# The residual gate moved from the final sum of a mixture of experts into each expert job, and from ScalarE's copy to a VectorE multiply

## The chip, the core and the metric

One core of one Trainium2 chip runs the whole program. Its engines are TensorE (PE in the profile, its weight loads PEld), VectorE (DVE), ScalarE (ACT), GpSimd (POOL) and SyncE (SP), which here only issues DMAs. The metric is the device time of one execution in microseconds, as the median over runs.

## What is computed

Two layers of a transformer over 1024 latent tokens and 256 context tokens, D = 1024. The second half of each layer is a mixture of experts: 4 groups of 8 experts, each token picks the best group and then two experts in it.

```python
h2 = modulate(rms_norm(x), mod[:, 3], mod[:, 4])
...
a = lax.ragged_dot(xs, w_gate, sizes)
u = lax.ragged_dot(xs, w_up, sizes)
y = lax.ragged_dot(jax.nn.silu(a) * u, w_down, sizes)
y = y * w.reshape(-1)[order][:, None].astype(y.dtype)
...
x = x + mod[:, 5] * f[: n * length].reshape(n, length, d)
ctx = ctx + cmod[5] * f[n * length:].reshape(n, c_len, d)
```

`mod[:, 5]` is a row of 1024 numbers that gates the result of the experts: one row for latent tokens, another one for context tokens. Layer 0 has both kinds of token (10 tiles of 128 tokens); layer 1 only latent ones (8 tiles), and context tokens are left out of its experts.

## The kernel before

`stage_experts` (L1824) is a layer's second half: routing, then `run_experts` (L2206), then `combine` (L2537).

**Jobs.** The rows that want an expert are dealt in tiles of 128; a tile with its expert is a job. There are 73 jobs over both layers (35 in layer 0, 38 in layer 1), in a hardware loop whose first and last turn are written apart (`each_job`, L2254). A job multiplies 128 rows by three weight matrices in float32 split in a high and a low part: ScalarE writes the high part (a cast), VectorE the difference, and TensorE makes three products of the parts. The weights of a job come in six DMAs of 1 MB from HBM (gate, up and down, two halves each), into one buffer for each half. A buffer is free again when its low part is made; SP then issues the load for the next job (L2279 to L2291), in the fixed order gate, up, down.

**Who does what in turn g.**
- PE (L2513): gate products of job g, up products of g, transposes of the rows of g+1, down products of g-1, transposes of the hidden rows of g (L2529). Down products (L2498) wait for the low parts of w_down: half 0 by DVE, half 1 by POOL.
- DVE (L2454): low parts of w_gate of g+1, hidden rows of g (L2461), low part of the rows of g+1 (L2451), low parts of w_up of g+1, low part of the transposed hidden rows of g (L2466), low part of half 0 of w_down of g. All low parts of weights are L2446, in `split`.
- ACT (L2358): silu of g (L2362), high parts of w_gate of g+1, of the rows, of w_up (L2342, L2348), then `result(g - 1)`: a copy of the down products out of PSUM (L2354) and its store to the scratch tensor ye (L2356); then the high part of the hidden rows (L2370) and of w_down.
- POOL: gathers the rows of g+2 (L2308, L2313), then makes the low part of half 1 of w_down of g (L2321, `rest_of_down`).

An instruction between two engines waits on a semaphore; each engine works its own list in order.

**After the jobs** DVE works out for every token in which two rows of ye its results lie, and with what weights (`result_rows`, `weights`). SP has loaded the two gate rows (L2293) and the tiles of the residual stream x1 meanwhile.

**combine.** For each tile, POOL gathers two tiles of results by index (L2551). ACT multiplies the first by its weight (L2560). DVE adds the second, weighted (L2568), multiplies by the gate row (L2571), adds x1 (L2575), and SP stores the tile (L2582). The next layer reads it; in layer 1 it is the output.

## Time and profile before

| what | value |
|---|---|
| median of 3 runs | 5024.54 us (5024.48 to 5027.9) |
| the profiled execution | 5028.48 us, its span 5026.9 us |
| PE busy | 4544.1 us, 90% of the span |
| DVE busy | 3313.1 us, 66% |
| ACT busy | 2469.6 us, 49% |
| POOL busy | 1190.5 us, 24% |
| expert jobs of layer 0 | about 1935 to 2597 us of the span |
| expert jobs of layer 1 | about 4266 to 4983 us |
| final sums | about 2600 to 2647, and 4986 to 5027 us |

The span runs from the first to the last instruction; the execution is 1.6 us longer than it. Busy shares are averages over very different stages; what bounds a stage is read from that stage alone.

### The profile page before, as it was taken

How to read it: one execution, taken by the hardware profiler on the slowest of the kernel's cores; microseconds unless marked ns; L12 is line 12 of the kernel's file. 1: busy time of each engine (PE TensorE's matmuls, PEld its weight loads, DVE VectorE, ACT ScalarE, POOL GpSimd, SP SyncE). 2: the span in 40 equal slices, each digit the busy share in tenths (PEclk: the TensorE clock that was granted, in tenths of full speed). 3: DMA queues.
4: the chain of work that ended last, by engine and by line, in shares of the span. 5: the costliest groups of instructions: out<-in, count | busy, mean ns of one | idle time of the engine just before them, and what ended most of it. 6: DMA issues, size and time to landing. Idle time of an engine off the chain costs nothing. (4 is left out here: it accounts for less than half of the span.)

```text
span 5026.9 us, 76001 instructions
## 1 busy us (share of the span) xinstructions
PE 4544.1 (90%) x25973; PEld 3776.5 (75%) x25973; DVE 3313.1 (66%) x5284; ACT 2469.6 (49%) x3062; POOL 1190.5 (24%) x921
## 2 busy tenths in 40 slices
PE   6999998888999897999957999999989987999995
PEld 4887877776877875877745878888867866787774
DVE  6653667676766567777777636677756437777776
ACT  3223555564233315777743225555633222777774
POOL 3650004400000013333334620053000001333333
PEclk8999999999999998999988999999999988999998
DMA  5645344264554566999995644253556345999998
GB/s 187 205 120 122 68 88 104 105 156 149 203 203 173 202 212 259 397 397 397 397 359 172 198 113 108 64 132 98 108 199 219 111 162 171 388 397 397 397 397 331
DMA packets 580934, 1089.06 MB, mean 217 GB/s; under 512 B 111780, under 2 KB 265540, under 8 KB 577688
## 3 DMA queue, kind: packets, MB, share of 16 engines
q1 hardware_dynamic: 531088, 919.53, 54.7%
q0 software_dynamic: 36272, 119.42, 6.5%
q10 hardware_dynamic: 13400, 47.85, 2.4%
q8 instruction: 102, 1.67, 0.1%
q14 instruction: 72, 0.59, 0.0%
HBM read 903.25 MB, written 183.43 MB: 216 GB/s over the span
## 5 line engine op out<-in xcount | busy, mean ns | idle before, releaser
L1747 PE MATMUL merge_acc<-ahead_wide,merge_w_split 128*128 128x512 f32 (+1 forms) x2880 | 637.7, 376 | 19.7 <-DMA ahead_wide<-hT 14.7
L1747 PEld LDWEIGHTS merge_acc<-ahead_wide,merge_w_split 128*128 128x128 f32 x2880 | 505.6, 190 | 126.7 <-issue 19.0
L648 PE MATMUL project_proj_acc<-ahead_wide,project_hT 128*128 128x512 f32 x2280 | 558.4, 397 | 2.7 <-DVE ahead_wide L471 1.3
L2446 DVE TENSOR_TENSOR experts_w_gate<-experts_raw_gate,experts_w_gate 128x2048 fp32r<-128x2048 f32 x146 | 362.1, 2485 | 297.2 <-ACT experts_w_gate L2342 297.2
L648 PEld LDWEIGHTS project_proj_acc<-ahead_wide,project_hT 128*128 128x128 f32 x2280 | 423.3, 189 | 93.3 <-DVE project_hT L501 5.4
L2321 POOL TENSOR_TENSOR experts_w_down<-experts_raw_down,experts_w_down 128x2048 fp32r<-128x2048 f32 x73 | 352.1, 4824 | 516.6 <-ACT experts_w_down L2342 516.6
L2493 PE MATMUL experts_gate_acc<-experts_w_gate,experts_rowsT 128*128 128x512 f32 x1752 | 432.3, 403 | 13.0 <-DVE experts_rowsT L2451 6.4
L962 DVE TENSOR_REDUCE attend_stat<-attend_scores 128x1 f32<-128x1280 f32 (+2 forms) x288 | 305.7, 1061 | 207.5 <-PE attend_scores L863 203.9
L2507 PE MATMUL experts_result_acc<-experts_w_down,experts_hiddenT 128*128 128x512 f32 x1752 | 430.1, 401 | 12.2 <-DVE experts_w_down L2446 12.2
L2493 PE MATMUL experts_up_acc<-experts_w_up,experts_rowsT 128*128 128x512 f32 x1752 | 420.6, 395 | 0.0
L2493 PEld LDWEIGHTS experts_gate_acc<-experts_w_gate,experts_rowsT 128*128 128x128 f32 x1752 | 327.1, 190 | 101.6 <-issue 22.1
L2507 PEld LDWEIGHTS experts_result_acc<-experts_w_down,experts_hiddenT 128*128 128x128 f32 x1752 | 327.0, 190 | 86.4 <-issue 12.6
L2493 PEld LDWEIGHTS experts_up_acc<-experts_w_up,experts_rowsT 128*128 128x128 f32 x1752 | 329.2, 188 | 79.6
L900 ACT COPY attend_probsT<-attend_scores 128x1024 f32<-128x1024 f32 (+1 forms) x288 | 216.3, 751 | 341.5 <-PE attend_scores L830 341.5
L2342 ACT CAST experts_w_gate<-experts_raw_gate 128x2048 fp32r<-128x2048 f32 x146 | 278.7, 1912 | 214.3 <-DMA experts_raw_gate<-in_w_exp_gate_dram 194.8
L1266 POOL TENSOR_TENSOR ahead_rows<-ahead_rows,attend_b_stat 128x640 f32<-128x640 f32 (+1 forms) x72 | 122.3, 1699 | 887.8 <-DVE attend_b_stat L1219 887.8
L2446 DVE TENSOR_TENSOR experts_w_up<-experts_raw_up,experts_w_up 128x2048 fp32r<-128x2048 f32 x146 | 327.3, 2284 | 0.7 <-ACT experts_w_up L2342 0.7
L1756 PE MATMUL merge_acc<-merge_yT,merge_w_split 128*128 128x512 f32 (+1 forms) x1440 | 320.0, 372 | 0.0
L2342 ACT CAST experts_w_up<-experts_raw_up 128x2048 fp32r<-128x2048 f32 x146 | 278.5, 1912 | 53.6 <-DMA experts_raw_up<-in_w_exp_up_dram 53.6
L912 ACT ACTIVATE attend_probs<-attend_scores,attend_stat 128x1280 f32<-128x1280 f32 (+2 forms) x288 | 284.7, 988 | 28.0 <-DVE attend_stat L970 13.3
L1610 ACT CAST merge_w_split<-ahead_rows 128x1536 fp32r<-128x1536 f32 x120 | 177.1, 1476 | 237.6 <-DMA ahead_rows<-in_w_merge_dram 129.8
L1756 PEld LDWEIGHTS merge_acc<-merge_yT,merge_w_split 128*128 128x128 f32 x1440 | 251.2, 188 | 52.6
(248 smaller groups left out, 8315.6 us busy)
## 6 DMA issues: line engine op xcount, KB each, us to landing
experts_raw_gate<-in_w_exp_gate_dram SPq DMA_DIRECT2D x146, 1024.0 KB, 14.0
experts_raw_up<-in_w_exp_up_dram SPq DMA_DIRECT2D x146, 1024.0 KB, 12.8
experts_raw_down<-in_w_exp_down_dram SPq DMA_DIRECT2D x146, 1024.0 KB, 11.5
ahead_rows<-in_w_merge_dram SPq DMA_DIRECT2D x120, 768.0 KB, 6.4
merge_mod_w_ada<-in_w_ada_rows_dram POOLq DMA_DIRECT2D x80, 512.0 KB, 3.7
qk<-project_staged SPq DMA_DIRECT2D x74, 512.0 KB, 3.4
ye<-ahead_rows ACTq DMA_DIRECT2D x73, 512.0 KB, 6.3
attend_keys<-qk SPq DMA_DIRECT2D x96, 320.0 KB, 5.7
```

The source lines that it names most:

```text
L648: m = pe.matmul(acc[g % 2][:, :], hT[:, a, q * KP + k, t * P:(t + 1) * P], w_split[n % SLOTS][:, c, k, :], start=(q == 0 and i == 0 and k ...
L900: act.copy(probsT[b][:, 0:n, :], scores[b][:, 0:n * P].rearrange("p (j n) -> p j n", n=P)).then_inc(ca.sem, 1)
L912: act.activation(probs[b][:, 0:sx.n * P], scores[b][:, sx.cols], ACT.Exp, scale=SCORE_SCALE, bias=stat[:, s % 4, 1:2], accum_out=stat[:, s ...
L962: dve.tensor_reduce(stat[:, k, 0:1], scores[b][:, sx.cols], AX.X, ALU.max).then_inc(mx.sem, 1)
L1610: act.copy(w_split[b][:, 0, :, :], w_raw[b][:, :, :]).then_inc(wh.sem, 1)
L1747: m = pe.matmul(acc[:, b, 0:w], w_split[b][:, a, k, :], hT[:, x, k, 0:w], start=(i == 0 and k == 0), stop=(i == 2 and k == KD - 1))
L1756: m = pe.matmul(acc[:, 3 + b, 0:w], w_split[b][:, a, KD + k, :], yT[:, x, b * KB + k, 0:w], start=(i == 0 and k == 0), stop=(i == 2 and k ...
L2321: pool.tensor_tensor(w[DOWN][:, 1, 1, :], raw[DOWN][:, 1, :], w[DOWN][:, 0, 1, :].bitcast(F32), ALU.subtract).then_inc(w_lo_pool.sem, 1)
L2342: act.copy(w[n][:, 0, half, :], raw[n][:, half, :]).then_inc(w_hi[n].sem, 1)
L2446: dve.tensor_tensor(w[n][:, 1, half, :], raw[n][:, half, :], w[n][:, 0, half, :].bitcast(F32), ALU.subtract).then_inc(w_lo[n].sem, 1)
L2493: m = pe.matmul(acc[:, :], xT[:, a, half * (KD // 2) + k, :], w[n][:, c, half, k * EH:(k + 1) * EH], start=(half == 0 and i == 0 and k == ...
L2507: m = pe.matmul(acc_y[:, c0 * 512:(c0 + 1) * 512], hT[:, a, half * (HK // 2) + k, :], w[DOWN][:, c, half, k * D + c0 * 512:k * D + (c0 + 1 ...
```

## The change

In words:
- The copy of each job's result out of PSUM goes from ACT to DVE and becomes a multiplication by the gate row (`result`, L2474 of the new kernel). On DVE it stands between the low parts of w_up of g+1 and the low part of the hidden rows of g. ACT keeps the store, now behind the high parts of w_down.
- In layer 0 a job can hold latent and context rows. POOL keeps the token number of each row (a cast of 128x1, L2325); DVE compares it with 1024 (L2467), makes the row's gate as "difference times flag plus latent row" (L2470, 128x1024, both inputs in SBUF), and multiplies with that (L2474). Once a layer DVE makes the difference of the two gate rows (L2500).
- The two gate rows are loaded ahead of the jobs rather than behind them (1 MB).
- The last job's result comes on DVE behind `result_rows` and `weights`.
- combine has no ACT and no gate: per tile, DVE makes y0 times weight plus x1, then plus y1 times weight.

```diff
@@ run_experts, SP
+            mod_rows(scr, l, 5, gate[:, :, :], sp).then_inc(gate_in.sem, 16)
             n_jobs = load_count(sp)
...
             each_job(sp, n_jobs, body)
-            mod_rows(scr, l, 5, gate[:, :, :], sp).then_inc(gate_in.sem, 16)
@@ POOL, gather
+                    if CONTEXT:
+                        pool.wait_ge(kind_read.sem, kind_read.done(g - 1))
...
+                if CONTEXT:
+                    pool.tensor_copy(row_token[:, ds(g, 1)], index[:, :]).then_inc(kind_read.sem, 1)
@@ ACT
-            def result(g):
-                act.wait_ge(dm.sem, dm.done(g))
-                if later(g, 1):
-                    act.wait_ge(y_out.sem, y_out.done(g - 1))
-                act.copy(y, acc_y[:, :]).then_inc(yd.sem, 1)
+            def store_result(g):
                 act.wait_ge(yd.sem, yd.done(g))
                 act.dma_start(scr["ye"][ds(g * P, P), :], y).then_inc(y_out.sem, 16)
...
-                if later(g, 1):
-                    result(g - 1)
                 act.wait_ge(ht.sem, ht.done(g))
                 act.copy(hT[:, 0, :, :], acc_h[:, :].rearrange("p (k n) -> p k n", n=P)).then_inc(hh.sem, 1)
                 split(DOWN, g)
+                if later(g, 1):
+                    store_result(g - 1)
@@ DVE
+            def result(g):
+                dve.wait_ge(dm.sem, dm.done(g))
+                if later(g, 1):
+                    dve.wait_ge(y_out.sem, y_out.done(g - 1))
+                row_gate = gate[:, 0, :]
+                if CONTEXT:
+                    dve.wait_ge(kind_read.sem, kind_read.done(g))
+                    take_waits(dve, gate_taken)
+                    dve.tensor_scalar(of_context[:, :], row_token[:, ds(g, 1)], float(NL * P), None, ALU.is_ge
+                                      ).then_inc(kind_known.sem, 1)
+                    dve.wait_ge(kind_known.sem, kind_known.done(g))
+                    dve.scalar_tensor_tensor(out=y, in0=gate[:, 1, :], scalar=of_context[:, 0:1],
+                                             in1=gate[:, 0, :], op0=ALU.mult, op1=ALU.add).then_inc(gate_picked.sem, 1)
+                    dve.wait_ge(gate_picked.sem, gate_picked.done(g))
+                    row_gate = y
+                dve.tensor_tensor(y, acc_y[:, :], row_gate, ALU.mult).then_inc(yd.sem, 1)
...
                     split(UP, g + 1)
+                if later(g, 1):
+                    result(g - 1)
                 dve.wait_ge(hh.sem, hh.done(g))
...
+            dve.wait_ge(gate_in.sem, gate_in.done(0))
+            if CONTEXT:
+                dve.tensor_tensor(gate[:, 1, :], gate[:, 1, :], gate[:, 0, :], ALU.subtract).then_inc(gate_diff.sem, 1)
+                dve.wait_ge(gate_diff.sem, gate_diff.done(0))
             each_job(dve, n_jobs, body)
             result_rows()
             weights()
+            result(n_jobs - 1)
@@ combine
-                act.activation(y[0][t][:, :], y[0][t][:, :], ACT.Copy, scale=weight[:, 0, t:t + 1]).then_inc(m1.sem, 1)
...
+                dve.scalar_tensor_tensor(out=y[0][t][:, :], in0=y[0][t][:, :], scalar=weight[:, 0, t:t + 1],
+                                         in1=x1[t], op0=ALU.mult, op1=ALU.add).then_inc(m1.sem, 1)
                 dve.wait_ge(y_in[1][t].sem, y_in[1][t].done(0))
                 dve.wait_ge(m1.sem, m1.done(t))
                 dve.scalar_tensor_tensor(out=y[0][t][:, :], in0=y[1][t][:, :], scalar=weight[:, 1, t:t + 1],
-                                         in1=y[0][t][:, :], op0=ALU.mult, op1=ALU.add).then_inc(m2.sem, 1)
-                dve.wait_ge(m2.sem, m2.done(t))
-                dve.tensor_tensor(y[0][t][:, :], y[0][t][:, :], gate[:, t // NL, :], ALU.mult).then_inc(m3.sem, 1)
...
-                dve.tensor_tensor(y[0][t][:, :], y[0][t][:, :], x1[t], ALU.add).then_inc(m4.sem, 1)
+                                         in1=y[0][t][:, :], op0=ALU.mult, op1=ALU.add).then_inc(m4.sem, 1)
```

DVE's list in one turn of layer 0's job loop, before (`ahead_rows` holds the rows, the hidden rows and the result y; `experts_result_acc` is the PSUM of the down products):

```order
L2446 TENSOR_TENSOR experts_w_gate<-experts_raw_gate,experts_w_gate 128x2048
L2461 TENSOR_TENSOR ahead_rows<-ahead_rows,experts_up_acc 128x512
L2450 REGISTER_ALU
L2451 TENSOR_TENSOR experts_rowsT<-experts_rowsT_acc,experts_rowsT 128x1024
L2446 TENSOR_TENSOR experts_w_up<-experts_raw_up,experts_w_up 128x2048 x2
L2466 TENSOR_TENSOR experts_hiddenT<-experts_hiddenT_acc,experts_hiddenT 128x512
L2445 ISA
L2446 TENSOR_TENSOR experts_w_down<-experts_raw_down,experts_w_down 128x2048
```

The same turn of DVE in the changed kernel:

```order
L2451 TENSOR_TENSOR experts_w_gate<-experts_raw_gate,experts_w_gate 128x2048
L2483 TENSOR_TENSOR ahead_rows<-ahead_rows,experts_up_acc 128x512
L2455 REGISTER_ALU
L2456 TENSOR_TENSOR experts_rowsT<-experts_rowsT_acc,experts_rowsT 128x1024
L2451 TENSOR_TENSOR experts_w_up<-experts_raw_up,experts_w_up 128x2048 x2
L2467 TENSOR_SCALAR experts_of_context<-experts_row_token 128x1
L2470 SCALAR_TENSOR_TENSOR ahead_rows<-experts_gate_rows,experts_of_context 128x1024
L2474 TENSOR_TENSOR ahead_rows<-experts_result_acc,ahead_rows 128x1024
L2490 TENSOR_TENSOR experts_hiddenT<-experts_hiddenT_acc,experts_hiddenT 128x512
L2450 ISA
L2451 TENSOR_TENSOR experts_w_down<-experts_raw_down,experts_w_down 128x2048
```

Three instructions have come between w_up and the hidden rows; in layer 1 it is only the last of them, L2474.

ACT's list in one turn, before:

```order
L2362 ACTIVATE ahead_rows<-experts_gate_acc 128x512
L2341 ISA
L2342 CAST experts_w_gate<-experts_raw_gate 128x2048 x2
L2348 CAST experts_rowsT<-experts_rowsT_acc 128x1024
L2342 CAST experts_w_up<-experts_raw_up 128x2048 x2
L2353 ISA
L2354 COPY ahead_rows<-experts_result_acc 128x1024
L2356 ISA
L2356 DMA ye<-ahead_rows 128x1024
L2370 CAST experts_hiddenT<-experts_hiddenT_acc 128x512
L2341 REGISTER_ALU
L2342 CAST experts_w_down<-experts_raw_down 128x2048 x2
```

and in the changed kernel:

```order
L2367 ACTIVATE ahead_rows<-experts_gate_acc 128x512
L2350 ISA
L2351 CAST experts_w_gate<-experts_raw_gate 128x2048 x2
L2357 CAST experts_rowsT<-experts_rowsT_acc 128x1024
L2351 CAST experts_w_up<-experts_raw_up 128x2048 x2
L2373 CAST experts_hiddenT<-experts_hiddenT_acc 128x512
L2350 REGISTER_ALU
L2351 CAST experts_w_down<-experts_raw_down 128x2048 x2
L2361 ISA
L2361 DMA ye<-ahead_rows 128x1024
```

The copy is gone from in front of the hidden rows and the casts of w_down, and the store has moved to the end of the turn.

## Rows read from the trace of the kernel before

**Rows 1.** Windows: layer 1's jobs, busy us of each engine, clock, DMA share, GB/s
```profile
4400.00:4500.00 100.00, 99.52 (x460) 80.33 (x459) 72.22 (x43) 75.75 (x54) 36.19 (x17) 1.00 1.04 397
```
**Rows 2.** Waits, 4300 to 4900 us: us in total, times, longest
```profile
ACT experts_w_gate L2342 <- DMA experts_raw_gate<-in_w_exp_gate_dram: 92.4, 63, 2.2
```
**Rows 3.** Timeline of PE, layer 0: start us, us, engine, line, what, count
```profile
1986.09 5.84 PE L2507 MATMUL experts_result_acc<-experts_w_down,experts_hiddenT 128*128 128x512 f32 x24
1991.77 0.60 PE L2529 MATMUL experts_hiddenT_acc<-experts_ident,ahead_rows 128*128 128x128 f32 x4
...
2004.19 5.83 PE L2507 MATMUL experts_result_acc<-experts_w_down,experts_hiddenT 128*128 128x512 f32 x24
...
2095.15 5.83 PE L2507 MATMUL experts_result_acc<-experts_w_down,experts_hiddenT 128*128 128x512 f32 x24
...
2113.65 5.83 PE L2507 MATMUL experts_result_acc<-experts_w_down,experts_hiddenT 128*128 128x512 f32 x24
...
2574.94 5.75 PE L2507 MATMUL experts_result_acc<-experts_w_down,experts_hiddenT 128*128 128x512 f32 x24
```
**Rows 4.** Timeline of one job of layer 1 on DVE, ACT, POOL and PE
```profile
4502.16 2.29 DVE L2446 TENSOR_TENSOR experts_w_gate<-experts_raw_gate,experts_w_gate 128x2048 fp32r<-128x2048 f32 x1 [0.21 <-ACT experts_w_gate L2342]
...
4504.37 0.68 DVE L2461 TENSOR_TENSOR ahead_rows<-ahead_rows,experts_up_acc 128x512 f32<-128x512 f32 x1
4504.97 1.22 DVE L2451 TENSOR_TENSOR experts_rowsT<-experts_rowsT_acc,experts_rowsT 128x1024 fp32r<-128x1024 f32 x1
...
4506.10 4.48 DVE L2446 TENSOR_TENSOR experts_w_up<-experts_raw_up,experts_w_up 128x2048 fp32r<-128x2048 f32 x2
...
4509.06 0.59 ACT L2370 CAST experts_hiddenT<-experts_hiddenT_acc 128x512 fp32r<-128x512 f32 x1 [0.55 <-ACT ahead_rows L2354]
4509.55 3.72 ACT L2342 CAST experts_w_down<-experts_raw_down 128x2048 fp32r<-128x2048 f32 x2
...
4511.49 2.29 DVE L2446 TENSOR_TENSOR experts_w_down<-experts_raw_down,experts_w_down 128x2048 fp32r<-128x2048 f32 x1 [0.30 <-ACT experts_w_down L2342]
...
4513.44 4.81 POOL L2321 TENSOR_TENSOR experts_w_down<-experts_raw_down,experts_w_down 128x2048 fp32r<-128x2048 f32 x1 [6.86 <-ACT experts_w_down L2342]
...
4517.94 2.47 DVE L2446 TENSOR_TENSOR experts_w_gate<-experts_raw_gate,experts_w_gate 128x2048 fp32r<-128x2048 f32 x1 [4.16 <-ACT experts_w_gate L2342]
...
4518.41 2.80 PE L2507 MATMUL experts_result_acc<-experts_w_down,experts_hiddenT 128*128 128x512 f32 x11
```
**Rows 5.** POOL's L2321 over both layers: duration ns min/median/max
```profile
L2321 POOL TENSOR_TENSOR experts_w_down<-experts_raw_down,experts_w_down x73: 4688/4725/5977, 1962.1 to 4973.0; 128x2048 fp32r<-128x2048 f32 x73
```
**Rows 6.** Timeline elsewhere: DVE instructions that start under a POOL instruction
```profile
2677.20 1.85 POOL L577 TENSOR_TENSOR project_turned<-project_normed,project_rope_table 128x256 f32<-128x256 f32 x2 [7.46 <-DVE project_normed L538]
...
2678.29 1.84 DVE L493 SCALAR_TENSOR_TENSOR ahead_rows<-ahead_rows,project_norm_stat,project_mod_rows 128x1024 f32<-128x1024 f32 x1
...
93.29 2.39 POOL L563 TENSOR_TENSOR project_rope_table<-project_rope,project_gains 128x576 f32<-128x576 f32 x1
94.34 1.21 DVE L501 TENSOR_TENSOR project_hT<-project_hT_acc,project_hT 128x1024 fp32r<-128x1024 f32 x1
```
**Rows 7.** Timeline, the start of layer 1's jobs, the second half of w_gate
```profile
4281.01 1.91 ACT L2342 CAST experts_w_gate<-experts_raw_gate 128x2048 fp32r<-128x2048 f32 x1 [0.80 <-DMA experts_raw_gate<-in_w_exp_gate_dram]
```
**Rows 8.** Timeline, the end of layer 1's jobs
```profile
4973.31 4.55 DVE L2418 TENSOR_TENSOR experts_beyond<-experts_tiles_sum,experts_tiles 128x32 f32<-128x32 f32 x1
...
4982.71 0.34 ACTq L2356 DMA_DIRECT2D ye<-ahead_rows  x1
...
4983.38 0.17 DVE L2441 TENSOR_TENSOR experts_weight<-experts_weight,experts_rel_exp 128x8 f32<-128x8 f32 x1
```
**Rows 9.** Timeline, layer 1's final sum: the first tile on DVE, and the last
```profile
4992.96 1.28 DVE L2568 SCALAR_TENSOR_TENSOR experts_y<-experts_y,experts_weight 128x1024 f32<-128x1024 f32 x1 [9.41 <-DMA experts_y<-ye,experts_row_of]
...
5015.53 1.15 ACT L2560 ACTIVATE experts_y<-experts_y,experts_weight 128x1024 f32<-128x1024 f32 x1 [2.59 <-DMA experts_y<-ye,experts_row_of]
...
5021.53 1.23 DVE L2575 TENSOR_TENSOR experts_y<-experts_y,experts_raw_up 128x1024 f32<-128x1024 f32 x1
```

24 lines of the change are left out of this document (12 added, 12 removed).

## The prediction

> **What bounds the kernel now.** I read the windows of the expert jobs first, then the waits, then PE's starts from job to job, then one job on all engines, and last the two ends of a layer's jobs. In layer 1's jobs PE is busy 99.5% of the time and DMA moves 397 GB/s at a share above 1 [rows 1]; a job's six loads, its gather and its store make some 7.3 MB, and 7.3 MB at 397 GB/s is 18.4 us. ACT waits for the gate weights' DMA about twice a job [rows 2]. The starts of PE's down products show two paces [rows 3]: 18.10 us (1986.09 to 2004.19) in a layer's first jobs, while loads issued ahead are still in hand, and 18.50 us (2095.15 to 2113.65) afterwards. So PE bounds the first six or seven jobs and the weights' DMA the rest; from 1986.09 to 2574.94 32 jobs take 588.85 us, 18.40 each.
>
> Close behind stands a third bound, DVE and POOL together. An instruction of DVE with both inputs in SBUF stops while POOL reads SBUF: L493 takes 1.84 us under L577, and the same form takes 1.28 alone [rows 6, 9]. L501, as large but with one input in PSUM, takes 1.21 us wholly under POOL's L563 [rows 6]. In the job loop: POOL's L2321 is free to work when DVE's w_down ends at 4513.78 and ends at 4518.25, 4.47 us later; it takes 4.69 undisturbed, so it needs the port from 0.22 us after its start [rows 4, 5]. DVE's next w_gate takes 2.47 instead of 2.29 and ends 4520.41, as if released at 4518.12, 0.13 before POOL's end [rows 4].
>
> **Each part of the change.**
>
> (1) Layer 1's jobs. DVE gets one multiplication of 128x1024 with an input in PSUM, 1.22 us as L2451 [rows 4]; it needs no port. ACT loses a copy of 1.0 us ahead of the hidden rows, so POOL's L2321 can start earlier, and DVE comes to w_down 1.2 us later: POOL goes first, and DVE's multiplication lies beside it. Count from a release R of the port. DVE: w_down 2.29, two w_gate 2.21 each (4502.16 to 4504.37), hidden 0.60, rows 1.13, two w_up 4.40, in all R+12.85 [rows 4]. PE can start its down products at R+2.4, takes 5.68 to the hidden transposes and 0.60 for these [rows 3]; ACT starts 0.1 later, takes 0.49 and 3.72, and POOL starts 0.17 after it [rows 4], at R+13.2; it has the port from R+13.4, to R+17.8. That is under 18.10: no job gets longer, cost 0. But PE now starts down products 2.4 us after POOL's release, where it started 0.16 after POOL's end (4518.25 to 4518.41): PE runs about 2.1 to 2.6 us later against the DMA, once. I take 2.4 at the end of the layer; 0 if the DMA of w_down lands so early that POOL starts earlier by as much.
>
> (2) Layer 0's jobs. Here DVE gets the flag (some 0.2, as a small step, L2441 to the next), L2470 (1.28) and L2474 (1.22) [rows 8, 9]. L2470 has both inputs in SBUF. It is ready at R+13.05, just ahead of POOL's R+13.4; so it takes the port until R+14.33, and POOL has it until 4.47 minus 0.13 later, R+18.7. Now the pair is the bound: 18.7 us a job against 18.40, over 32 jobs +9. Bounds: 0, if the DMA's pace covers it (18.5 for most jobs), and the case below where POOL goes first. The rows of L493 speak for taking it in full.
>
> The Trainium skill, page "SBUF — State Buffer", section "Who interferes with whom", says that a VectorE instruction with two SBUF inputs contends with a GpSimd instruction that reads SBUF, and one with at most one SBUF input doesn't; the trace agrees (1.84 for 1.28, and 1.21 for 1.21). By it L2470 costs the 9 us and L2474 nothing; without a port to share, both would lie in DVE's idle time and the sum would be 9 us less.
>
> (3) The gate rows, 1 MB, go ahead of the second job's weights. The queue is full there: ACT already waits 0.80 us for the second half of w_gate [rows 7], and the hidden rows of job 0 follow it on DVE. 1 MB at 397 GB/s is 2.6 us: +2.6 in layer 1, and in layer 0, where I see no such wait but little slack, +2. Bounds 0 and 2.6 each. At the end of the jobs the load was covered, so nothing comes back. DVE's own wait for it, and the difference of 1.22 us, fall in idle time before the second job's weights. POOL's cast and SP's other issues are covered too (POOL idles 6.9 us ahead of L2321 [rows 4]); without that cover the cast would cost its own few tenths per job.
>
> (4) The last job's result. Before, ACT copied it as soon as PE was done, store at 4982.71. Now it stands behind DVE's small steps, which end at 4983.55, because their first waits for POOL (4.55 us for a step of 0.2) [rows 8]. With 1.22 for the multiplication and 0.17 to the store that is 4984.9; ACT's missing copy and its issue let POOL start some 1.1 earlier: 4983.8, so +1.1. In layer 0 L2467 and L2470 add 1.5, and POOL waits 1.0 for L2470 and what follows: +3.6. With the 2.4 of (1): layer 1 +3.5.
>
> (5) The final sum. DVE took 1.28+1.23+1.23, 3.7 us a tile, 29.8 in all for layer 1; now it takes two of 1.28, 2.6 a tile. That is not all saved: the first gathered tile of the last pair landed only at 5015.5 [rows 9], and landings come every 3.7 us there. The second lands some 1.9 later, 5017.4; stores that now go out earlier share the DMA and push it by up to 1.8, I take 0.9. One instruction follows: 5019.6 against 5022.76, so -3. Bounds: -6 (both land at 5015.5) and -1.5. Layer 0 the same, -3.
>
> **Sum.** Layer 0: 2 + 9 + 3.6 - 3 = +11.6. Layer 1: 2.6 + 0 + 3.5 - 3 = +3.1. Together +15 us: 5028.48 becomes 5043.5. The profiled execution is 3.9 above the median, so for the median 5040.
>
> **Rivals.**
> - *POOL ahead of L2470.* The margin is 0.35 us, and DVE's list has two more entries between w_up and the flag. If POOL is first, L2470 (1.32 with its wait), L2474 (1.14) and the hidden rows (0.6) stand behind its release, ahead of w_down: the cycle is 17.7 + 3.1 = 20.8. All 32 jobs: +67 more, 5107; a third of them 5062. For it: the small margin; against: every other delay (DMA, PE) makes POOL later. The same page and section gives the port to whichever engine asks first, for the whole instruction; by it this case would be 5107. Chance 0.15.
> - *Hidden by the DMA.* L2470 finds its place inside the DMA's 18.5, and (3) is absorbed: the sum is +3 to +6, 5028 to 5031. For it: ACT waits on DMA in every job; against: 18.7 is more than 18.5, and the first jobs have no such wait. Chance 0.22.
> - *Faster.* The gathers land every 2.6 us or sooner once the sum is shorter, so that DVE's 1.1 per tile come back whole: -9 and -11 for 8 and 10 tiles, jobs unchanged, tails +4.7: 5009. It decides if the last landing is before 5012. Against it: 5015.5 was set without DVE. Chance 0.05.
> - The forecast, 5040 (5033 to 5047): chance 0.58.
>
> **Range and chances.** 5027 to 5070: it takes in the hidden case and a partial loss of the port; outside lie the full loss (0.1) and the faster cases (0.07). What a measurement can tell from no change is 0.2%, 10 us: faster than 5014.5 has 0.05; 5014.5 to 5034.6 0.24; slower 0.71.
>
> **What would show it.** PE's down products in layer 0 18.6 to 18.8 us apart from the first jobs on; in layer 1 18.1, then 18.5. POOL's L2321 in layer 0 stretched to some 5.6 us, since it starts under L2470; in layer 1 4.7, and DVE's w_down stretched in both. DVE's final sums some 3 us shorter and waiting for gathers. Wrong if w_down on DVE still ends before POOL starts, if layer 0's pace is 18.5 or 20.8, or if the second job's hidden rows start no later than before.

## The result and the profile after

The changed kernel takes 5047.7 us (median of 6 runs, 5039.6 to 5051.2) against 5024.5 (6 runs, 5020.4 to 5027.9): a ratio of 1.0046, 95% interval 1.0033 to 1.0058, or +23 us. The forecast was 5040, +15, with a range from 5027 to 5070. The direction and most of the mechanism held, and the time lies in the range; but the change costs half as much again as forecast, and three terms of the sum were wrong. By the stretches below, two of them nearly cancel, and the third, layer 0's jobs, makes up most of the difference.

I cut each layer's experts into five stretches: *start* (first transposes of rows to first down products), *jobs* (first down products to those of the last job but one: 33 jobs in layer 0, 36 in layer 1), *step* (last but one to last), *tail* (last down products to first gather) and *sum* (first gather to the end of the last sum). In us, from the two profiled executions:

| | start | jobs | step | tail | sum | together |
|---|---|---|---|---|---|---|
| layer 0 before | 33.5 | 607.3 | 12.3 | 13.2 | 43.9 | 710.1 |
| layer 0 after | 37.6 | 623.8 | 11.9 | 17.5 | 43.2 | 734.0 |
| layer 1 before | 34.1 | 662.1 | 12.3 | 12.9 | 36.4 | 757.6 |
| layer 1 after | 37.1 | 663.2 | 11.2 | 15.2 | 35.0 | 761.6 |

That is +24 in layer 0 and +4 in layer 1. The profiled execution is only 18.2 us longer than the one before (5046.65 against 5028.48), since the unchanged stages took 9.5 us less in it (4.0 ahead of layer 0's jobs, 5.5 between the layers). So stretches are compared below, and whole times only by their medians.

The windows of the profile before, layer 0's jobs and layer 1's. The columns, as in [rows 1], are the stretch and its length; the busy time of PE, PEld, DVE, ACT and POOL with the number of instructions; the granted clock, the DMA share and GB/s:

```profile
2100.00:2500.00 400.00, 397.28 (x1818) 319.53 (x1817) 298.91 (x174) 306.33 (x218) 134.99 (x65) 1.00 1.04 397
4400.00:4900.00 500.00, 496.88 (x2275) 399.94 (x2275) 373.75 (x218) 383.39 (x272) 168.96 (x81) 1.00 1.04 397
```

and of the profile after:

```profile
2100.00:2500.00 400.00, 389.07 (x1773) 312.09 (x1772) 398.53 (x233) 281.52 (x190) 159.65 (x84) 1.00 1.02 386
4400.00:4900.00 500.00, 497.35 (x2274) 400.42 (x2273) 500.00 (x245) 366.52 (x243) 189.62 (x82) 1.00 1.04 397
```

DVE goes from 75% to all of the time in both layers, but a good part of that is time in which it is stopped while POOL works: in layer 1 its low part of w_down, 2.29 us before, takes some 6.3. There that costs little: PE stays at 99.5% and DMA at 397 GB/s. In layer 0 more is lost: PE falls from 99.3 to 97%, DMA from 397 to 386 GB/s. The waits, layer 0, 2000 to 2590 us (in total, times, longest):

```profile
ACT ahead_rows L2367 <- DVE ahead_rows L2474: 77.5, 30, 3.4
...
ACT experts_w_down L2351 <- DMA experts_raw_down<-in_w_exp_down_dram: 24.4, 31, 2.3
...
PE experts_result_acc L2536 <- DVE experts_w_down L2451: 13.1, 11, 2.0
```

Before, none of the three came up from job to job; PE waited for w_down ahead of the layer's last down products only (6.1 us). The last of the three is the one on PE's path. A regular job of layer 0, in the timeline (start us, us, engine, line):

```profile
2278.53 1.29 DVE L2470 SCALAR_TENSOR_TENSOR ahead_rows<-experts_gate_rows,experts_of_context 128x1024 f32<-128x1024 f32 x1
2278.75 5.58 POOL L2330 TENSOR_TENSOR experts_w_down<-experts_raw_down,experts_w_down 128x2048 fp32r<-128x2048 f32 x1 [5.37 <-ACT experts_w_down L2351]
2279.85 1.23 DVE L2474 TENSOR_TENSOR ahead_rows<-experts_result_acc,ahead_rows 128x1024 f32<-128x1024 f32 x1
...
2281.59 4.89 DVE L2451 TENSOR_TENSOR experts_w_down<-experts_raw_down,experts_w_down 128x2048 fp32r<-128x2048 f32 x1
...
2286.63 5.82 PE L2536 MATMUL experts_result_acc<-experts_w_down,experts_hiddenT 128*128 128x512 f32 x24
```

POOL starts 0.22 us behind L2470, is stopped by it and takes 5.58 us; DVE's w_down is then stopped in turn, 4.89 for 2.29, and PE starts when it ends. The next job:

```profile
2297.12 1.28 DVE L2470 SCALAR_TENSOR_TENSOR ahead_rows<-experts_gate_rows,experts_of_context 128x1024 f32<-128x1024 f32 x1
2298.03 1.91 ACT L2351 CAST experts_w_down<-experts_raw_down 128x2048 fp32r<-128x2048 f32 x1 [2.31 <-DMA experts_raw_down<-in_w_exp_down_dram]
...
2300.13 4.64 POOL L2330 TENSOR_TENSOR experts_w_down<-experts_raw_down,experts_w_down 128x2048 fp32r<-128x2048 f32 x1 [8.16 <-ACT experts_w_down L2351]
2300.18 6.74 DVE L2451 TENSOR_TENSOR experts_w_down<-experts_raw_down,experts_w_down 128x2048 fp32r<-128x2048 f32 x1
...
2307.06 3.26 PE L2536 MATMUL experts_result_acc<-experts_w_down,experts_hiddenT 128*128 128x512 f32 x13 [1.98 <-DVE experts_w_down L2451]
```

Here the second half of w_down lands late: ACT waits 2.31 us for it, POOL can start only at 2300.13, when L2470 and L2474 are over, nothing lies beside it but w_down, and the job takes 20.43 us (2286.63 to 2307.06). In layer 0 the first two steps from job to job are 18.11, 20 are 18.6 (18.56 to 18.63), and 11 are longer, 18.86 to 20.43. The 11 are just those in which ACT waits 1.1 us or more (1.12 to 2.31) for the second half of w_down, so that POOL starts 1.4 to 3.0 us behind L2470, when that is over. In the 20 ACT waits 0.65 at most, POOL starts 0.2 to 1.04 us behind L2470 and ends 5.8 us behind its start, whenever it started.

### The profile page after: what moved, and what is told of

It is laid out like the page before. It is cut to its first block and busy times, and to the rows that moved or that the text cites. A ratio compares the mean times of both kernels' runs of the same rounds, so it can differ in the third digit from the quotient of the medians.

```text
span 5045.1 us, 76203 instructions
## 1 busy us (share of the span) xinstructions
PE 4549.7 (90%) x25973; PEld 3776.7 (75%) x25973; DVE 3622.8 (72%) x5410; ACT 2393.6 (47%) x2971; POOL 1263.8 (25%) x956
## 5 line engine op out<-in xcount | busy, mean ns | idle before, releaser
L1747 PEld LDWEIGHTS merge_acc<-ahead_wide,merge_w_split 128*128 128x128 f32 x2880 | 504.5, 190 | 128.9 <-issue 19.3
L2451 DVE TENSOR_TENSOR experts_w_down<-experts_raw_down,experts_w_down 128x2048 fp32r<-128x2048 f32 x73 | 395.6, 5419 | 0.9 <-ACT experts_w_down L2351 0.9
L2451 DVE TENSOR_TENSOR experts_w_gate<-experts_raw_gate,experts_w_gate 128x2048 fp32r<-128x2048 f32 x146 | 340.1, 2367 | 22.8 <-ACT experts_w_gate L2351 22.8
L2451 DVE TENSOR_TENSOR experts_w_up<-experts_raw_up,experts_w_up 128x2048 fp32r<-128x2048 f32 x146 | 327.0, 2280 | 0.0
L2351 ACT CAST experts_w_down<-experts_raw_down 128x2048 fp32r<-128x2048 f32 x146 | 277.6, 1914 | 48.5 <-DMA experts_raw_down<-in_w_exp_down_dram 48.3
L912 ACT ACTIVATE attend_probs<-attend_scores,attend_stat 128x1280 f32<-128x1280 f32 (+2 forms) x288 | 284.7, 989 | 29.5 <-DVE attend_stat L970 13.6
## 6 DMA issues: line engine op xcount, KB each, us to landing
experts_raw_gate<-in_w_exp_gate_dram SPq DMA_DIRECT2D x146, 1024.0 KB, 11.2
experts_raw_up<-in_w_exp_up_dram SPq DMA_DIRECT2D x146, 1024.0 KB, 11.7
```

The lines of the kernel that those rows point to most:

```text
L912: act.activation(probs[b][:, 0:sx.n * P], scores[b][:, sx.cols], ACT.Exp, scale=SCORE_SCALE, bias=stat[:, s % 4, 1:2], accum_out=stat[:, s ...
L1747: m = pe.matmul(acc[:, b, 0:w], w_split[b][:, a, k, :], hT[:, x, k, 0:w], start=(i == 0 and k == 0), stop=(i == 2 and k == KD - 1))
L2351: act.copy(w[n][:, 0, half, :], raw[n][:, half, :]).then_inc(w_hi[n].sem, 1)
L2451: dve.tensor_tensor(w[n][:, 1, half, :], raw[n][:, half, :], w[n][:, 0, half, :].bitcast(F32), ALU.subtract).then_inc(w_lo[n].sem, 1)
```

## The experiments

All times below are from each kernel's own profiled execution, cut as above; medians stand against those of the kernel before measured beside it. Labels are told apart by their number.

| | layer 0: start | jobs | step | tail | sum | layer 1: start | jobs | step | tail | sum | median, before beside it |
|---|---|---|---|---|---|---|---|---|---|---|---|
| e1 | 38.5 | 611.5 | 11.2 | 16.0 | 42.4 | 38.4 | 663.0 | 11.2 | 15.2 | 35.3 | 5035.4, 5025.7 |
| e2 | 36.8 | 667.2 | 13.6 | 17.7 | 42.7 | 38.2 | 663.0 | 11.2 | 15.2 | 35.1 | 5100.1, 5025.7 |
| e3 | 37.2 | 611.9 | 11.9 | 17.5 | 42.9 | 37.1 | 651.3 | 11.2 | 15.2 | 34.6 | 5028.0, 5025.7 |
| e4 | 33.4 | 622.4 | 11.9 | 17.5 | 42.7 | 33.2 | 668.5 | 11.2 | 15.2 | 35.1 | 5050.3, 5025.7 |
| e5 | 37.7 | 609.4 | 11.7 | 17.4 | 42.8 | 38.3 | 663.3 | 11.2 | 15.2 | 35.3 | 5041.0, 5026.8 |
| e6 | 37.4 | 617.3 | 11.9 | 16.2 | 42.1 | 38.7 | 663.1 | 11.2 | 13.9 | 34.9 | 5046.2, 5026.8 |
| e7 | 38.7 | 608.0 | 17.5 | 15.8 | 42.3 | 38.2 | 663.1 | 11.2 | 15.2 | 35.5 | 5041.3, 5026.8 |
| e8 | 37.1 | 604.2 | 12.3 | 12.8 | 43.8 | 38.4 | 659.9 | 12.3 | 12.5 | 36.4 | 5029.9, 5026.8 |
| e10 | 37.1 | 665.2 | 19.3 | 14.9 | 42.7 | 38.7 | 657.6 | 12.2 | 14.1 | 35.2 | 5091.0, 5022.5 |
| e11 | 33.6 | 621.2 | 11.9 | 17.5 | 42.4 | 33.6 | 667.6 | 11.2 | 15.2 | 35.0 | 5058.2, 5022.5 |
| e12 | 37.8 | 627.0 | 13.4 | 17.6 | 42.6 | 38.1 | 662.9 | 11.2 | 15.2 | 30.4 | 5047.4, 5022.5 |
| e9 | 33.9 | 607.9 | 12.3 | 13.2 | 44.3 | 36.2 | 657.9 | 12.2 | 13.7 | 34.8 | 5018.6, 5023.5 |

The jobs of layer 0 are the same code in the changed kernel, e6 and e12, and took 623.8, 617.3 and 627.0: a single execution of that stretch is good to some 5 us where its late jobs are in it. Layer 1's, in the changed kernel and the six kernels that leave them alone (e1, e2, e5, e6, e7, e12), lie between 662.9 and 663.3. The stages ahead of and between the experts are the same code everywhere and differ too, by up to 8 and 6 us between these executions (e11 apart, which delays what comes first). The 95% interval of a median's distance to the kernel before is 5 us to either side for e1 and 6 for the changed kernel and e5. So a stretch tells more of its own cause than the whole time does.

### Is it L2470, and is it the port? (e1, e5, e2)

e1 leaves the flag and L2470 out:

```diff
-                    dve.tensor_scalar(of_context[:, :], row_token[:, ds(g, 1)], float(NL * P), None, ALU.is_ge
...
-                    dve.scalar_tensor_tensor(out=y, in0=gate[:, 1, :], scalar=of_context[:, 0:1],
...
-                    row_gate = y
```

> The changed kernel without the flag and the instruction that makes each row's gate in layer 0 (all rows are multiplied by the latent row, so the context rows' gate is left out). Measure: from layer 0's first down products to those of the last but one job, 33 jobs; before 607.3 us, after 623.8. Theory (the instruction with two SBUF inputs takes the shared port ahead of POOL, the cycle gets 18.57 us and no slack is left for late weights): 33 jobs take 607 to 609, no job above 18.6 after the first ones, whole time 14 to 17 below after. Rival 1 (the result's multiplication on DVE and ACT's silu behind the store do it, whatever makes the gate): 619 to 624, whole time at most 4 below after. Rival 2 (the gate rows at the start or POOL's cast and its wait): no change, 623.

Measured: 611.5, and 12.3 us less in the whole time. Both rivals fall, but the theory's own numbers were missed as well: the jobs take 2.5 to 4.5 us more than its 607 to 609, the whole time drops by less than its 14 to 17, and steps of 18.75 to 19.6 stay where none was to be above 18.6. Short steps of 18.1 to 18.2 stand between them. With the result on DVE the weights' lead is short in layer 0 too (below).

e5 keeps DVE's time, within 0.2 us a job, but gives the instruction an input in PSUM:

```diff
-                    dve.wait_ge(kind_known.sem, kind_known.done(g))
-                    dve.scalar_tensor_tensor(out=y, in0=gate[:, 1, :], scalar=of_context[:, 0:1],
-                                             in1=gate[:, 0, :], op0=ALU.mult, op1=ALU.add).then_inc(gate_picked.sem, 1)
+                    dve.tensor_tensor(y, acc_y[:, :], gate[:, 0, :], ALU.mult).then_inc(gate_picked.sem, 1)
...
-                    row_gate = y
```

> The changed kernel with the instruction that makes each row's gate (1.28 us, two SBUF inputs) replaced by a multiplication of the result in PSUM by the latent row (1.22 us, one SBUF input), whose output the next instruction overwrites; all rows get the latent row, so the context rows' gate is left out. DVE's time stays; only the port isn't taken. The one-input forms tried before took the port (5.0 us for 0.75 under POOL). Theory (it is the port): 33 jobs of layer 0 take 610 to 613 us, as without the instruction (611.5), and POOL's low part of w_down takes 4.7 or less where it starts in this stretch. Rival (DVE's time of 1.3 us, wherever its inputs lie): 620 to 626, as the changed kernel (623.8).

Measured: 609.4. POOL's instruction, grouped by line from 2000 to 2560 us, of e5 (first line), and of the changed kernel (second; busy us, mean ns, idle before):

```profile
L2330 POOL TENSOR_TENSOR experts_w_down<-experts_raw_down,experts_w_down 128x2048 fp32r<-128x2048 f32 x31 | 143.7, 4636 | 194.8 <-ACT experts_w_down L2351 194.8
```
```profile
L2330 POOL TENSOR_TENSOR experts_w_down<-experts_raw_down,experts_w_down 128x2048 fp32r<-128x2048 f32 x30 | 152.1, 5069 | 187.8 <-ACT experts_w_down L2351 187.8
```

With a PSUM input the same time on DVE costs 2 us over 33 jobs and not 16, and POOL is never stretched (4.62 to 4.66 in all 33): it is the port, not DVE's work. e7 below, with 1.2 us more of DVE's work in every job and no second SBUF input, agrees. The whole time follows in part only. e5's median is 14.2 above the kernel before where the changed kernel's is 23.2 above, 9 us less for some 14 in the stretch; in its profiled execution layer 0 took 15.1 less, and the stages around the experts, whose code is the same, 9.9 more. Why they did is open.

e2 was meant as the same test with inputs of another kind, and turned out to be one of its own:

```diff
-                    dve.scalar_tensor_tensor(out=y, in0=gate[:, 1, :], scalar=of_context[:, 0:1],
-                                             in1=gate[:, 0, :], op0=ALU.mult, op1=ALU.add).then_inc(gate_picked.sem, 1)
+                    dve.tensor_scalar(y, gate[:, 0, :], of_context[:, 0:1], None, ALU.mult
+                                      ).then_inc(half_picked.sem, 1)
+                    dve.wait_ge(half_picked.sem, half_picked.done(g))
+                    dve.tensor_scalar(y, gate[:, 0, :], 1.0, None, ALU.mult).then_inc(gate_picked.sem, 1)
```

> The changed kernel with the instruction that makes each row's gate (1.28 us, two SBUF inputs) replaced by two of one SBUF input each (0.7 us each, 1.4 together; they write the latent row times the flag and then the latent row, so the difference for context rows is left out). DVE's time is as long as before, only the port is not taken. Theory (port): 33 jobs of layer 0 take 607 to 611 us against 623.8, POOL's low part of w_down starts under these instructions and takes 4.7, not 5.3 to 5.6. Rival (DVE's own time, 1.5 us more a job ahead of the hidden rows): 620 to 626, the same as after or longer. If these forms too take the port (two-element mode), they do as the old one: 621 to 626 with POOL at 5.3 or more.

Measured: 667.2, worse than every case that I had put down. The timeline of e2:

```profile
2100.81 4.59 POOL L2331 TENSOR_TENSOR experts_w_down<-experts_raw_down,experts_w_down 128x2048 fp32r<-128x2048 f32 x1 [6.04 <-ACT experts_w_down L2352]
2100.96 5.00 DVE L2471 TENSOR_SCALAR ahead_rows<-experts_gate_rows,experts_of_context 128x1024 f32<-128x1024 f32 x1
...
2106.00 0.69 DVE L2474 TENSOR_SCALAR ahead_rows<-experts_gate_rows 128x1024 f32<-128x1024 f32 x1
```

This form has one SBUF input and takes 0.75 us alone (754 ns in the median of 33), yet it was stopped for POOL's whole time. The Trainium skill, page "SBUF — State Buffer", section "Who interferes with whom", counts `tensor_scalar` among the forms that can take the shared ports as well, when they run at their double rate; the trace agrees (0.75 for 1024 elements alone, 5.00 under POOL). So the number of SBUF inputs by itself, as the prediction has it, doesn't tell which instructions stay clear of POOL. And POOL came first, by 0.15 us: e2 shows at work what the rival "POOL ahead of L2470" describes, with most steps at 19.6 to 21.2 us.

### Why 623.8 and not 612: late weights (e3)

```diff
+                    if n == UP:
+                        sp.dma_start(raw[n][:, half, 0:1024], expert_half(io, l, ds(e, 1), n, half)[:, 0:2, :]
+                                     ).then_inc(raw_in[n][half].sem, 16)
+                        continue
```

> The changed kernel with only half of each w_up load after the first job (1 MB less a job, 6.3 MB; the rest of w_up keeps what was there, so half of w_up is left out). DMA then needs 15.9 us a job and is never late. Theory (layer 0's loss is 18.57 us of DVE and POOL in every job, plus late weights in a third of them that the tight cycle cannot absorb): layer 0's 33 jobs take 611 to 614 us, 18.57 each without the 12 jobs of 18.9 to 20.4; layer 1 goes to PE's 18.11 (36 jobs, 652 to 654 against 663.2). Rival (the long jobs come from DVE, POOL and ACT alone): still 12 or so jobs above 18.8 in layer 0, 620 or more.

Measured: 611.9 and 651.3, with every step in layer 0 from the third on at 18.55 to 18.59, and in layer 1 at 18.11. The windows of e3:

```profile
2100.00:2500.00 400.00, 397.44 (x1811) 319.04 (x1810) 398.53 (x238) 282.08 (x196) 198.86 (x86) 1.00 0.90 338
4400.00:4900.00 500.00, 500.00 (x2321) 407.73 (x2319) 500.00 (x251) 362.49 (x249) 182.40 (x83) 1.00 0.94 347
```

So DVE and POOL alone make 31 x 18.57 + 2 x 18.11 = 611.9 us. PE and then the DMA make 607.3 without them, as the kernel before shows. Together they make 623.8: the 11 long steps are 11.8 us above 18.57. Neither bound explains that. Without the transfers (e3) the long steps are gone; without L2470 at the port (e5) single steps still reach 19.5, but short ones beside them make up for it, and 33 take 609.4. A late half of w_down costs little while DVE and POOL have time to spare, and is lost when they have none. That the DMA falls to 386 GB/s for 397 fits this, if a buffer that comes free late leaves it idle; this last step is argued, no run takes it apart.

### What does the earlier load of the gate rows cost? (e8, e4, e11)

e8 is the kernel before with that one line moved:

```diff
+            mod_rows(scr, l, 5, gate[:, :, :], sp).then_inc(gate_in.sem, 16)
             n_jobs = load_count(sp)
...
             each_job(sp, n_jobs, body)
-            mod_rows(scr, l, 5, gate[:, :, :], sp).then_inc(gate_in.sem, 16)
```

> The kernel before with only the load of the two gate rows moved ahead of the jobs. Theory (1 MB ahead of the second job's weights delays its w_gate by 2.6 us, and PE's longer pause then costs 1.2 more at the lower clock): from the first transposes of rows to the first down products 37.0 to 38 us in both layers (before 33.5 and 34.1), then layer 0's 33 jobs 607 to 611. Whole time 6 to 9 above before. Rival (the later start comes from the new waits and instructions on DVE): 33.5 to 34.5, whole time within 2.

Measured: the start is 3.6 and 4.3 us longer, as foreseen; but then PE keeps its 18.11 for 15 jobs instead of 6 in layer 0 (13 instead of 7 in layer 1), because the DMA has 4 us more lead, and 3.1 and 2.1 us come back. Both layers together: +2 us by the stretches, +3.1 by the medians, a ratio of 1.0009 (1.0000 to 1.0019). The theory was right for the start and wrong for the time.

The start costs more than 1 MB of DMA because PE's pause gets longer. In the kernel before, PE's gate products of layer 1's second job, the hidden transposes ahead of them, and the window over the products (granted clock third from the end):

```profile
4285.90 0.66 PE L2529 MATMUL experts_hiddenT_acc<-experts_ident,ahead_rows 128*128 128x128 f32 x4 [1.64 <-DVE ahead_rows L2461]
4287.11 5.85 PE L2493 MATMUL experts_gate_acc<-experts_w_gate,experts_rowsT 128*128 128x512 f32 x24 [0.55 <-DVE experts_rowsT L2451]
```
```profile
4287.00:4293.00 6.00, 5.89 (x25) 4.81 (x26) 5.86 (x4) 6.00 (x5) 0.97 (x1) 1.00 1.03 352
```

The same in the changed kernel:

```profile
4302.02 0.76 PE L2558 MATMUL experts_hiddenT_acc<-experts_ident,ahead_rows 128*128 128x128 f32 x4 [3.67 <-DVE ahead_rows L2483]
4303.23 7.04 PE L2522 MATMUL experts_gate_acc<-experts_w_gate,experts_rowsT 128*128 128x512 f32 x24 [0.45 <-DVE experts_rowsT L2456]
```
```profile
4303.00:4309.00 6.00, 5.77 (x20) 4.65 (x21) 6.00 (x5) 5.64 (x4) 0.18 (x1) 0.76 1.05 392
```

Before, PE had been idle 1.64 us ahead of the hidden transposes and ran at 1.00 (2.4 GHz). Now it had been idle 3.67 us, and part of the stretch is at the lower level (1.2 GHz), mean 0.76: the same 24 products take 7.04 us, +1.2. Layer 0 shows the same: idle for 3.38 us instead of 1.13, granted clock 0.72, 7.39 us for 5.86, +1.5.

e4 loads the rows behind the second job's w_gate and w_up, and DVE waits for them after the first job:

```diff
-            mod_rows(scr, l, 5, gate[:, :, :], sp).then_inc(gate_in.sem, 16)
...
-            each_job(sp, n_jobs, body)
+            body(0, False)
+            mod_rows(scr, l, 5, gate[:, :, :], sp).then_inc(gate_in.sem, 16)
+            with sp.Fori(1, n_jobs - 1) as g:
...
```

> The changed kernel with the two gate rows loaded behind the second job's w_gate and w_up rather than ahead of them; DVE waits for them after the first job. Theory (1 MB ahead of the second job's weights costs 2 to 2.6 us a layer once): from the first transposes of rows to the first down products 35.4 and 34.5 us in layers 0 and 1 against 37.6 and 37.1 (before 33.5 and 34.1); of that 0 to 2.6 comes back later in layer 0, where the DMA is the bound. Whole time 2 to 5 below after. Rival (the start is longer because of DVE's waiting in its list, whichever load is first): 37 in both. In the first half of layer 0 the store and result are as in after.

Measured: starts of 33.4 and 33.2, better than I had expected, but nothing in the whole time (5050.3), where 2 to 5 below the changed kernel was expected. In layer 1 start and jobs together are 701.7 against 700.2. In layer 0 the first three steps are 21.83, 20.93 and 19.64: DVE's difference of the gate rows, once 1.23 us, now stood under POOL and took 5.65, and the two jobs after it found POOL ahead of L2470, which took 5.45 and 5.56.

e11 issues the load ahead of the first gather instead:

```diff
+            mod_rows(scr, l, 5, gate[:, :, :], sp).then_inc(gate_in.sem, 16)
             sp.wait_ge(x_in.sem, x_in.done(0))
...
-            mod_rows(scr, l, 5, gate[:, :, :], sp).then_inc(gate_in.sem, 16)
```

> The changed kernel, whole in its results, with the load of the two gate rows issued at the start of the experts' block, before SP waits for the first gather; the DMA engines are idle there. Theory (it was 1 MB in the queue ahead of the second job's weights): from the first transposes of rows to the first down products 33.5 to 34.5 us in both layers against 37.6 and 37.1; the first gather is at most 1 us later. Then the jobs give part of it back: PE runs at 18.11 for fewer jobs, the DMA bound comes earlier, and from the first rows to the last but one job's down products layer 1 takes 698 to 700 us against 700.2. Rival (PE's later start is free, because the DMA bound takes what it gives): start 34, but the sum of start and jobs unchanged within 0.5 us in layer 1.

Measured: starts 33.6, and start plus jobs in layer 1 701.1 against 700.2: as the rival has it, an earlier start gives PE nothing there, since the DMA bound takes it (the rival's "within 0.5 us" was missed by 0.4). And the first gather was late, not by 1 but by 6 us. Of e11, then of the changed kernel, POOL's load of the index and its first gather:

```profile
4276.89 0.57 POOL L2315 DMA_DIRECT2D experts_index<-token_of  x1 [4.51 <-POOLq L1906]
...
4283.05 5.03 POOL L2320 DMA_INDIRECT ahead_rows<-h,experts_index  x1 [5.58 <-DMA experts_index<-token_of]
...
4291.51 0.90 PE L2514 MATMUL experts_rowsT_acc<-experts_ident,ahead_rows 128*128 128x128 f32 x3 [25.76 <-DMA ahead_rows<-h,experts_index]
```
```profile
4271.10 0.57 POOL L2315 DMA_DIRECT2D experts_index<-token_of  x1 [4.24 <-POOLq L1906]
4274.49 1.36 POOL L2320 DMA_INDIRECT ahead_rows<-h,experts_index  x1 [2.81 <-DMA experts_index<-token_of]
```

The index's 512 bytes landed behind 1 MB (5.58 for 2.81), and the gather took 5.03 to issue: 14.6 us from the index's issue to PE, where it was 8.3 (4271.10 to 4279.41). This delay lies ahead of the stretches of the table and comes once a layer; with it, e11 is slower than the changed kernel by some 10 us.

### Layer 1's lead, and the place of the result (e10)

e8 shows what layer 1 would be if only the gate rows had moved: jobs 659.9. The changed kernel has 663.2, so the result on DVE costs 3.2. Where it goes: the issue of w_down's next load by SP against PE's down products, a job of e8, then one of the changed kernel:

```profile
4373.97 5.84 PE L2507 MATMUL experts_result_acc<-experts_w_down,experts_hiddenT 128*128 128x512 f32 x24
...
4386.45 4.86 SPq L2284 DMA_DIRECT2D experts_raw_down<-in_w_exp_down_dram  x2
```
```profile
4388.92 5.84 PE L2536 MATMUL experts_result_acc<-experts_w_down,experts_hiddenT 128*128 128x512 f32 x24
...
4400.48 6.00 DVE L2451 TENSOR_TENSOR experts_w_down<-experts_raw_down,experts_w_down 128x2048 fp32r<-128x2048 f32 x1
4406.67 0.93 SPq L2289 DMA_DIRECT2D experts_raw_down<-in_w_exp_down_dram  x2
```

SP issues the first half's load 12.48 us behind PE in e8 and 17.75 in the changed kernel, because DVE's w_down takes 6.00 under POOL. e10 moves the result behind w_down (and ACT's store behind the next w_gate, so that nobody waits):

```diff
...
-                if later(g, 1):
-                    result(g - 1)
                 dve.wait_ge(hh.sem, hh.done(g))
...
                 split(DOWN, g)
+                if later(g, 1):
+                    result(g - 1)
```

> The changed kernel, whole in its results, with VectorE's result of job g-1 moved from ahead of the hidden rows of job g to behind the low part of w_down, and ScalarE's store of it behind the high parts of the next turn's w_gate. Theory for layer 1 (the multiplication ahead of w_down lets POOL take the port first, w_down's half 0 takes 6.0 to 6.3 us and its buffer comes free 5.3 us later against PE, so the weights' DMA has less lead): PE's pace of 18.11 lasts 13 to 15 jobs after the start, not 5 or 6, and from the first down products to the last but one takes 659.5 to 660.5 us as in the kernel before with the gate rows ahead (659.9), against 663.2; DVE's w_down takes 2.3 again. Rival (the lead is lost by POOL's slower gathers or by the store's place): still 663. Layer 0: L2470 then always meets POOL (5 us in place of 1.28) and w_gate comes 1.3 later behind the port's release; the port's own work is the same, 16.9 us a job, and nothing but the hidden rows and the rows lies outside it, so 18.6 to 18.8 a job, 615 to 624 in all; above 640 if more than that lies in series.

Measured, layer 1: 657.6, PE at 18.11 for 21 jobs, w_down at 2.29 again, SP's issue at +11.2. The theory holds, and the lead is even longer than in e8 and than expected (13 to 15 jobs); e10 moves the result and its store together, so it doesn't tell the one from the other. Layer 0 missed by far: 20.20 us in nearly every job. The timeline of e10:

```profile
2178.98 4.63 POOL L2330 TENSOR_TENSOR experts_w_down<-experts_raw_down,experts_w_down 128x2048 fp32r<-128x2048 f32 x1 [8.49 <-ACT experts_w_down L2351]
2179.30 6.45 DVE L2457 TENSOR_TENSOR experts_w_down<-experts_raw_down,experts_w_down 128x2048 fp32r<-128x2048 f32 x1
...
2185.86 1.28 DVE L2476 SCALAR_TENSOR_TENSOR ahead_rows<-experts_gate_rows,experts_of_context 128x1024 f32<-128x1024 f32 x1
2187.18 1.22 DVE L2480 TENSOR_TENSOR ahead_rows<-experts_result_acc,ahead_rows 128x1024 f32<-128x1024 f32 x1
```

POOL is 0.3 us ahead of w_down on DVE, so w_down, L2476 and also L2480, which needs no port, stand in series behind POOL. I had counted the port's work (16.9) and overlooked that DVE's list is in order: what stands behind a stopped instruction is stopped with it.

### The same sum without the port (e7)

```diff
+                    dve.scalar_tensor_tensor(out=y, in0=acc_y[:, :], scalar=of_context[:, 0:1],
+                                             in1=gate[:, 1, :], op0=ALU.mult, op1=ALU.mult).then_inc(gate_picked.sem, 1)
...
+                    dve.tensor_tensor(acc_y[:, :], acc_y[:, :], gate[:, 0, :], ALU.mult).then_inc(latent_part.sem, 1)
...
+                    dve.tensor_tensor(y, acc_y[:, :], y, ALU.add).then_inc(yd.sem, 1)
```

> The changed kernel, whole in its results, with the choice of gate rows in layer 0 made without two SBUF inputs: result times flag times difference to SBUF, result times latent row in PSUM, and the sum of both, three instructions of 1.22 us with one PSUM input each in place of 1.28 + 1.22. DVE has 1.2 us more work a job. Theory (port): DVE's list from POOL's release ends the hidden rows at +17.3 us, still before POOL's release at +17.8, so 33 jobs of layer 0 take 610 to 614 us against 623.8, and the whole time is 10 to 13 below that of the changed kernel. Rival (DVE's time): 33 x 19.8 = 653, slower by 20 or more.

Measured: layer 0's jobs 608.0 with 1.2 us more work on DVE each, below the expected 610 to 614. The last step is 17.5 instead of 11.9, since there POOL took the port 0.05 us ahead of DVE's w_down, which took 6.59. With that step in it, layer 0 as a whole is 11.8 us shorter than in the changed kernel (722.2 for 734.0) and layer 1 1.5 longer. The median is only 6.4 below (8.7 if each is held against the kernel before beside it), where 10 to 13 were expected; as with e5, why the whole time follows only in part is open.

### The ends (e6, e12)

```diff
             result_rows()
-            weights()
             result(n_jobs - 1)
+            weights()
...
+                act.activation(acc[t % 4][:, :], y[0][t][:, :], ACT.Copy, scale=weight[:, 0, t:t + 1]).then_inc(m1.sem, 1)
...
+                dve.scalar_tensor_tensor(out=acc[t % 4][:, :], in0=y[1][t][:, :], scalar=weight[:, 1, t:t + 1],
+                                         in1=acc[t % 4][:, :], op0=ALU.mult, op1=ALU.add).then_inc(m2.sem, 1)
...
+                dve.tensor_tensor(y[0][t][:, :], acc[t % 4][:, :], x1[t], ALU.add).then_inc(m4.sem, 1)
```

> The changed kernel with two edits behind the jobs. (a) The last job's result comes between the steps for the rows and those for the weights. Theory (it stands behind the small steps): from the last down products to the first gather 15.2 - 1.4 = 13.8 us in layer 1 and 17.5 - 1.4 = 16.1 in layer 0; rival (the gathers wait for something else): unchanged. (b) The final sum goes through PSUM: ScalarE writes first result times weight there, VectorE adds second times weight in PSUM, then adds x1 out of PSUM, so that no instruction of VectorE has two SBUF inputs. Theory (gathers that start under such an instruction wait for it, which stretched them from 0.94 to as much as 1.9 us): all gathers take 0.94 to 0.97, the first to the last gather's start 18.7 us in layer 1 (21.2 in the changed kernel, 18.9 before) and from the first gather to the last sum 34 us or less in layer 1 (35.0), 41.5 or less in layer 0 (43.2). Rival (the gathers are slow because the DMA engines are busy with them and with the stores): gathers still up to 1.9, sums 35 and 43. The jobs themselves as in the changed kernel.

Measured: (a) tails 16.2 and 13.9, as expected, within 0.1. (b) The gathers' issue, of the changed kernel and of e6 (duration ns min/median/max):

```profile
L2580 POOL DMA_INDIRECT experts_y<-ye,experts_row_of x36: 933/986/1917, 2620.9 to 5027.2; - x36
```
```profile
L2581 POOL DMA_INDIRECT experts_y<-ye,experts_row_of x36: 933/937/977, 2617.9 to 5024.6; - x36
```

The gathers take 0.93 to 0.98 now, so DVE's instructions had been stretching them; but the sums moved only to 42.1 (from 43.2) and 34.9 (from 35.0), where 41.5 and 34 or less were expected. The issue was stretched, and it was hardly the bound. The windows over layer 1's final sum in the kernel before, then over both sums in the changed kernel:

```profile
4987.00:5022.00 35.00, 0.00 (x0) 0.00 (x0) 28.49 (x24) 9.18 (x8) 14.70 (x16) 0.50 0.89 345
```
```profile
2621.00:2664.00 43.00, 0.00 (x0) 0.00 (x0) 25.48 (x20) 0.00 (x0) 25.65 (x20) 0.50 0.93 354
5006.00:5041.00 35.00, 0.00 (x0) 0.00 (x0) 20.50 (x16) 0.00 (x0) 17.60 (x16) 0.50 0.91 345
```

In both kernels the DMA engines move 345 GB/s in layer 1's sum; they are busy 0.89 of the time before, and 0.93 and 0.91 after. e12 takes bytes away:

```diff
-                sp.dma_start(dst, y[0][t][:, :]).then_inc(stored.sem, 16)
...
+                    sp.dma_start(out[0, t * P:(t + 1) * P, 0:128], y[0][t][:, 0:128]).then_inc(stored.sem, 16)
```

> The changed kernel with layer 1's final sum storing only the first 128 of 1024 columns of every tile of the output (the rest is left out): 0.46 MB less a tile, 3.7 of 12.6 MB. Theory (the final sum is bound by the DMA engines, not by DVE, ScalarE or POOL): from the first gather to the last sum 26 to 30 us in layer 1 against 35.0; layer 0 unchanged at 43. Rival (each pair of gathers takes its time from issue to landing, whatever else moves): 33 to 35.

Measured: 30.4, between the two, nearer to the theory (26 to 30 against 33 to 35). The sum follows the bytes, though not in full: 4.6 us less for 3.7 MB, which at 397 GB/s would be 9.2. The DMA engines are busy 0.84 of the time there, at 295 GB/s. So bytes bound the sum in part; what bounds the rest no run shows.

### Put together (e9)

```diff
+            if not CONTEXT:
+                sp.dma_start(gate[:, 0, :], scr["mod"][l, 0, 5 * D:6 * D].partition_broadcast(P)
+                             ).then_inc(gate_in.sem, 16)
...
                 split(DOWN, g)
+                if not CONTEXT and later(g, 1):
+                    result(g - 1)
```

> A version put together from what the runs so far show, whole in its results. Layer 0 as in the kernel before (ScalarE's copy, gate rows loaded behind the jobs, gate in the final sum). Layer 1 with the gate in the jobs, VectorE's result behind the low part of w_down and ScalarE's store behind the next w_gate, one gate row loaded ahead of the jobs (0.5 MB, not 1), the last job's result between the steps for rows and for weights. Both final sums through PSUM. Theory, from the stretches already measured: layer 0 from the first rows to the last sum 708 to 710 us (before 710.1: sum 1 to 2 shorter); layer 1 start 36.5 to 38.5, jobs 657.5 to 660, last two steps 25, sum 34.9, together 755 to 757 (before 757.6). Whole time 1 to 4 below before, a ratio of 0.9993 or so, at the edge of what can be told. It is 20 below the changed kernel. If what a later start gives to the DMA is the only gain, layer 1 comes out at 757.6 or above and the version equals the kernel before.

Measured: layer 1 754.8 against 757.6; layer 0 711.6 against 710.1, where the sum through PSUM, 44.3, gave nothing. Median 5018.6 against 5023.5, ratio 0.9991 (0.9982 to 1.0000): some 28 us faster than the changed kernel when each is held against the kernel before beside it, and faster than the one before by 0.1%, if at all.

## Why the prediction came out as it did

- **(1) Layer 1's jobs: right in mechanism and nearly in size.** POOL goes first in nearly all jobs, and PE starts its down products 2.30 us after POOL's end, where it had been 0.13 (2.4 forecast from the port's release). PE loses lead once: 2.4 forecast, 3.2 measured, between e8 and the changed kernel. One detail was wrong: L2474 lies beside POOL for 0.4 us at most, as POOL starts 0.8 to 1.7 us behind it; what stands under POOL is w_down. e10 shows that the place of the result and its store does it.
- **(2) Layer 0's jobs: right mechanism, size missed.** L2470 takes the port and the cycle becomes 18.57 (18.7 forecast), from the third step on. POOL takes 5.58 where it starts 0.2 us behind L2470 (5.6 forecast), but 5.01 in the median of 33, as it mostly starts later. The cycle alone is +4.6 against 607.3. (The 4.69 that the working takes for POOL undisturbed was still a little stretched: alone it takes 4.63.) The step that failed is "the pair is the bound: 18.7 against 18.40, +9": it took two bounds that lie 0.1 us apart as if the larger alone would count. In the profiled execution the jobs took 16.5 more, 10 to 20 over the three executions of the same code; 11.8 of the 16.5 is late weights in a cycle with no slack (e3). Against e8, which has the earlier load too and 604.2, it is 19.6. That the term came as near as 9 to 16.5 is luck in part: 18.7 for 18.57 put in 4 us that aren't there and stood in for some of what was left out.
- **(3) The gate rows: "not given back" was wrong.** The start did get longer, by 4.1 and 3.0 (2 and 2.6 forecast; the clock's 1.2 in layer 1 was not foreseen, and the same in layer 0 gave 1.5 more), but e8 shows 3.1 and 2.1 coming back in the jobs. e4 and e11, with the start restored, gained nothing in layer 1. For layer 0 of the changed kernel, where DVE and POOL and not the DMA set the pace, no run shows whether anything comes back.
- **(4) The last result: right.** Step and tail together +1.2 in layer 1 (+1.1 forecast) and +4.0 in layer 0 (+3.6).
- **(5) The final sum: missed.** -0.7 in layer 0 and -1.3 in layer 1 for -3 each, beyond even the nearer bound of -1.5. The failed step is that one landing is pushed by 0.9 and the rest of DVE's time comes back. Layer 1's sum moves 345 GB/s with either kernel, with the DMA engines 0.89 busy before and 0.91 after: they were near the bound already, and 1.1 us less of DVE per tile gave little. e12 supports this in part.
- **The rivals.** "Hidden by the DMA" was wrong in its premise that a cycle near the DMA's own would be absorbed: here it cost more than the cycle's own excess. Its other half, that (3) is absorbed, was nearer than the forecast: in e8 5.2 of 7.9 us came back. "POOL ahead of L2470" did not come up in the changed kernel's profiled execution, but in e12's, whose layer 0 has the same code, it did twice (L2470 at 5.53, one step of 22.42 and one of 20.85), and in e4's. e2 and e10 show relatives of it with other instructions stopped, at 20.2 to 21.2 us a job (20.8 forecast) where it lasts, from margins of 0.15 to 0.3 us. The small margin on which the forecast gave it a chance was real. "Faster" would have needed a final sum that DVE bounds.

What gave the changed kernel its +23: by medians, each held against the kernel before beside it, some 3 from the load (e8), 9 to 13 from L2470 (changed kernel against e5 and e1), and the rest, 7 to 11, by the stretches from the result on DVE in both layers' jobs and tails, less what the final sums gave. Each of these shares is good to 5 us or so at best.

## What to carry to other kernels

Two resources whose cycles lie within a per cent of each other (here 18.57 and 18.48 us) need not give the longer of the two: here 33 jobs took 617 to 627 us together, 612 and 607 with one of them as the bound. So a cost that brings a second resource up to the first is best priced with a test that takes one of them away. Ask of each instruction that moves to VectorE whether it needs the port that GpSimd uses, and put those that don't where they lie beside GpSimd's work, behind nothing that can be stopped. Where every engine waits a little for transfers, read the DMA share of that stretch before counting instructions: 0.89 in the final sum before the change was the sign that DVE's saved time would not come back whole.

## What was not expected of the hardware

- A gather that POOL issues while a VectorE instruction with two SBUF inputs runs is stopped like POOL's arithmetic. During the changed kernel's layer 0 jobs, 31 of 32 gathers of rows start under w_gate's low part and end 0.87 or 0.88 us after its end, 1.1 to 2.2 long. In the kernel before, 31 of the 32 start under L2451, the low part of the rows, which has an input in PSUM, and take 0.98 to 1.00; the other one starts under w_up's low part, ends 0.87 after it and takes 2.24. In layer 1's final sum eight ended 0.81 to 0.83 after L2591 or L2595. The same section of the Trainium skill's "SBUF — State Buffer" infers that a `tensor_tensor` does not hold up the making of descriptors, as it takes only the read side; these indirect gathers wait, and the measurement decides for them (that it is their reading of the index that waits was not tried).
- A one-input instruction of 0.75 us took 5.00 us under POOL (e2): DVE's own speed was no sign that it left the port alone.
- A load of 1 MB issued into idle DMA engines delayed a load of 512 bytes behind it, and the gather after that, by 6 us (e11).
